# A recurrence joined to the block before it, its query multiplies divided between two engines, and two pieces of side work spread out

**Profiler page.** The page is one execution under the profiler, slowest core; times in us unless marked ns, Lnnn a source line. Parts: engine busy times, 40 slices in busy tenths (PEclk is TensorE's granted clock), DMA queues, the critical chain, the costliest instruction groups (busy, mean ns, idle before and its releaser), DMA issues. The chain is left out here.

```text
span 2774.7 us, 37638 instructions
## 1 busy us (share of the span) xinstructions
PE 2653.3 (96%) x13709; PEld 2236.2 (81%) x13709; DVE 1903.4 (69%) x3063; ACT 1060.7 (38%) x1691; POOL 1323.4 (48%) x622
## 2 busy tenths in 40 slices
PE   8999999999999999899898999998999889999997
PEld 7888887655788887678686899998999878888885
DVE  5446242787754445599655187778999779989887
ACT  4232321555242333242212133335666634444443
POOL 4444442112344445344143457773322367888783
PEclk9999999999999999998898999999999999999998
DMA  5444342113244444232002355557999999999994
GB/s 193 143 152 138 105 163 61 54 54 103 80 134 143 152 139 143 83 104 64 16 16 78 91 156 163 166 164 287 400 389 388 383 355 385 388 383 383 389 386 170
DMA packets 190333, 537.18 MB, mean 194 GB/s; under 512 B 14352, under 2 KB 96400, under 8 KB 170128
## 3 DMA queue, kind: packets, MB, share of 16 engines
q1 hardware_dynamic: 88112, 304.13, 33.3%
q0 software_dynamic: 18432, 134.23, 12.0%
q10 hardware_dynamic: 83680, 97.46, 10.2%
HBM read 480.19 MB, written 55.57 MB: 193 GB/s over the span
## 5 line engine op out<-in xcount | busy, mean ns | idle before, releaser
L358 POOL TENSOR_TENSOR ring_low<-ring,ring_high 128x1024 fp32r<-128x1024 f32 x323 | 800.6, 2480 | 1020.3 <-ACT ring_high L318 1015.4
L318 ACT ACTIVATE ring_high<-ring 128x1024 fp32r<-128x1024 f32 x354 | 373.9, 1057 | 648.8 <-PE ps L415 517.3
L413 PE MATMUL ps<-u,ring_high 128*128 128x512 f32 (+1 forms) x1520 | 572.2, 376 | 20.3 <-DVE u L520 9.4
L414 PE MATMUL ps<-u,ring_high 128*128 128x512 f32 (+1 forms) x1520 | 566.5, 373 | 0.0
L415 PE MATMUL ps<-u,ring_low 128*128 128x512 f32 (+1 forms) x1520 | 566.4, 373 | 0.0
L358 POOL TENSOR_TENSOR ring_low_more<-ring,ring_high_more 128x1024 fp32r<-128x1024 f32 x103 | 269.4, 2619 | 150.6 <-ACT ring_high_more L318 150.1
L413 PEld LDWEIGHTS ps<-u,ring_high 128*128 128x128 f32 x1520 | 287.3, 189 | 64.2 <-POOL ring_low L641 9.4
L414 PEld LDWEIGHTS ps<-u,ring_high 128*128 128x128 f32 x1520 | 287.4, 189 | 40.7 <-issue 1.4
L415 PEld LDWEIGHTS ps<-u,ring_low 128*128 128x128 f32 x1520 | 287.2, 189 | 40.1
L2795 POOL DMA_INDIRECT fetched_rows<-in_peer_uv,fetch_index x128 | 158.5, 1238 | 179.2 <-DVE ps L2815 138.0
L3414 DVE TENSOR_TENSOR expert_product<-group_acts,group_weights 128x384 f32<-128x384 f32 x128 | 167.0, 1305 | 66.5 <-issue 47.6
(11 more groups left out here) (465 smaller groups left out, 5238.7 us busy)
## 6 DMA issues: line engine op xcount, KB each, us to landing
ring<-in_peer_u SPq DMA_DIRECT2D x128, 512.0 KB, 4.6
ring<-in_peer_uv SPq DMA_DIRECT2D x128, 512.0 KB, 7.4
ring<-in_ffn_gu SPq DMA_DIRECT2D x88, 512.0 KB, 3.6
ada_weights<-in_ada_w SPq DMA_DIRECT2D x48, 512.0 KB, 3.9
ring<-in_ffn_down SPq DMA_DIRECT2D x48, 512.0 KB, 3.6
expert_acts<-kept_acts ACTq DMA_DIRECT2D x128, 192.0 KB, 5.2
expert_weights<-weight_stage ACTq DMA_DIRECT2D x24, 1024.0 KB, 9.0
group_acts<-expert_acts ACTq DMA_DIRECT2D x15, 1536.0 KB, 21.1
```

Of the source, the lines that this page charges most:

```text
L318: act.activation(k.highs[p], k.ring[:, s], ACT.Copy).then_inc(k.high_ready[p].sem, 1)
L358: pool.tensor_tensor(k.lows[p], k.ring[:, s], k.highs[p].bitcast(F32), ALU.subtract)\
L413: pe.matmul(out, k.highs[p][:, w], high, start=first, stop=False)
L414: pe.matmul(out, k.highs[p][:, w], low, start=False, stop=False)
```

**Old kernel.**

| | before |
| --- | --- |
| median of 3 runs | 2774.1 us (2771.65 to 2775.94) |
| profiled execution | 2776.33 us, span 2774.7 us |
| TensorE busy | 2653.3 us (96%) |
| VectorE busy | 1903.4 us (69%) |
| ScalarE busy | 1060.7 us (38%) |
| GpSimd busy | 1323.4 us (48%) |
| mean granted clock of TensorE | 0.976 |

**Computes.**

```python
# end of block one
h = h + 0.5 * swiglu(rmsnorm(h, norm_ffn2), ffn2_gate, ffn2_up, ffn2_down)
h = rmsnorm(h, norm_final)
# mixer of block two: the shift comes from the conditioning
u = rmsnorm(h, norm_mix_w) * (1 + sc1) + sh1
q, f_logit, i, g, s = split(u @ w_in)             # 4 x 512 columns and 512 for s
o_s5 = s5(s)                                      # y = gelu(...); y * sigmoid(y @ w_glu + b_glu)
# gated recurrence (hgrn), 4 heads of 128
f = lb + (1 - lb) * sigmoid(f_logit);  k = 1 - f;  q = silu(q) * 128 ** -0.5
# state[t] = f[t] * state[t-1] + k[t] (x) v[t];  o[t] = q[t] @ state[t]
o_hg = rmsnorm(o, gn_w) * silu(g)
h = h + gt1 * (concat(o_hg, o_s5) @ w_out)
```

**Change tried.** Four things are changed. The shift products of the four first weight tiles are done after tiles 0, 1 and 2 of the first iteration of the down projection, one, one and two of them, instead of all before the first tile of the second iteration; their four loads are issued ahead of the stream's own. The norm tiles on GpSimd come one after each chunk, from the second, instead of up to three after each iteration. The recurrence shares the block of the state-space layer, with semaphores in place of the block's end, and its last gating steps are interleaved so that the sigmoids run ahead; the transposes of the values come after level 0. At each level GpSimd multiplies three quarters of a half's queries, and VectorE the last quarter.

```diff
@@ Unshifted
-    def work(self, dve):
+    def work(self, dve, t):
         step = lambda ins: self.k.dve_steps.then(dve, ins)
-        dve.wait_ge(self.loaded.sem, 16 * SLOTS)
-        for n in range(SLOTS):
+        if t == 0:
+            dve.wait_ge(self.loaded.sem, 16 * SLOTS)
+        for n in ((0,), (1,), (2, 3), ())[t]:
             view = self.room[n][:].rearrange("p (a n) -> p a n", a=KD)
             step(dve.tensor_tensor(view, view, self.shift.unsqueeze(2).to_broadcast((P, KD, P)), ALU.mult))
             step(dve.tensor_reduce(self.rows[:, n], view.rearrange("p a n -> p n a"), AX.X, ALU.add))
@@ residual
-            stream.load(sp, (lambda i: under.load(sp, i)) if under is not None else None)
+            if under is not None:
+                under.load(sp)
+            stream.load(sp)
...
                     dve.wait_ge(k.tile_folded.sem, i * 4 + k.tile_folded.at(t + 1))
+                    if under is not None and i == 0:
+                        under.work(dve, t)
...
-                if under is not None and i == 1:
-                    under.work(dve)
                 add_tiles(i)
@@ acted_tiles
-        def norm_tiles(i):
-            for t in range(3 * i, min(3 * i + 3, KD)):
-                shifted.norm_tile(pool, t)
-
-        stream.split_low(pool, norm_tiles)
+        for c in range(1, tiles):
+            stream.low_chunk(pool, c // SLOTS, c % SLOTS)
+            if 2 <= c < KD + 2:
+                shifted.norm_tile(pool, c - 2)
...
-            if j < 3 and 3 * i + j < KD:
-                shifted.gain_tile(act, 3 * i + j)
+            if 4 * i + j < KD:
+                shifted.gain_tile(act, 4 * i + j)
@@ hgrn
-def hgrn(k, r):
+def hgrn(k, r, block, sigmoid):
...
-    with nc.Block() as block:
+    if True:
         @block.tensor
         def _(pe):
             def diagonal(g):
+                pe.wait_ge(sigmoid.sem, 2 * (g + 1))
+                pe.wait_ge(r.gated.sem, 1)
...
+            def turn_values():
+                for t in range(QT):
+                    for h in range(HEADS2):
+                        tr = pe.transpose(k.ps[:, t, h * P:(h + 1) * P], r.v[:, h, t * P:(t + 1) * P], k.ident[:])
+                    tr.then_inc(r.turned.sem, 1)
+
             diagonal(0)
             diagonal(1)
-            for t in range(QT):
-                for h in range(HEADS2):
-                    tr = pe.transpose(k.ps[:, t, h * P:(h + 1) * P], r.v[:, h, t * P:(t + 1) * P], k.ident[:])
-                tr.then_inc(r.turned.sem, 1)
+            pe.wait_ge(r.gated.sem, 2)
             for l in range(OWN):
                 for g in range(2):
                     score(l, g)
+                if l == 0:
+                    turn_values()
@@ hgrn, GpSimd
-                    query = r.flat_query[:, half * g:half * (g + 1)].rearrange("p (c two b) -> p c two b", two=2, b=b)[:, :, 1]
-                    decay = r.folds[l][:, (half >> l) * g:(half >> l) * (g + 1)].rearrange("p (c two) -> p c two", two=2)
-                    over = decay[:, :, 0].unsqueeze(2).to_broadcast((P, half // (2 * b), b))
+                    most, first = 3 * half // 4, half * g
+                    query = queries(r.flat_query[:, first:first + most], b)
+                    decay = r.folds[l][:, first >> l:(first + most) >> l].rearrange("p (c two) -> p c two", two=2)
+                    over = decay[:, :, 0].unsqueeze(2).to_broadcast((P, most // (2 * b), b))
                     pool.tensor_tensor(query, query, over, ALU.mult).then_inc(r.queried[g].sem, 1)
@@ hgrn, VectorE, in update(l, g)
                 dve.tensor_tensor(key, key, over(1), ALU.mult).then_inc(r.updated[g].sem, 1)
+                last = slice(half * g + 3 * half // 4, half * (g + 1))
+                query = queries(r.flat_query[:, last], b)
+                decay = r.folds[l][:, last.start >> l:last.stop >> l].rearrange("p (c two) -> p c two", two=2)
+                first = decay[:, :, 0].unsqueeze(2).to_broadcast((P, half // (8 * b), b))
+                dve.tensor_tensor(query, query, first, ALU.mult).then_inc(r.quarter[g].sem, 1)
@@ s5_chunks, ScalarE
+                def round_gated(m):
+                    act.wait_ge(mixed.sem, m + 1)
+                    act.activation(k.v.high[:, 4 + m], out[:, m], ACT.Copy).then_inc(rounded.sem, 1)
+
                 for m in range(4):
                     act.wait_ge(product.sem, m + 1)
                     act.activation(out[:, m], k.ps[:, 4 + m], ACT.Sigmoid, bias=k.vec("glu_b")[:, m:m + 1])\
                        .then_inc(gated.sem, 1)
-                    act.wait_ge(mixed.sem, m + 1)
-                    act.activation(k.v.high[:, 4 + m], out[:, m], ACT.Copy).then_inc(rounded.sem, 1)
+                    if m > 0:
+                        round_gated(m - 1)
+                round_gated(3)
```

More of the change, by code:

```diff
@@ L757, in wait_tile, with load @@
         pe.wait_ge(self.ready.sem, t + 1)
-    def load(self, sp, i):
+    def load(self, sp):
         pass
-    def work(self, dve):
+    def work(self, dve, t):
         pass
@@ L777, in __init__, with load, work @@
         self.scaled = Signal(ctx, k.nc, "first_tiles_scaled")
-    def load(self, sp, i):
-        if isinstance(i, int) and i > 0:
-            return
+    def load(self, sp):
         for n in range(SLOTS):
             sp.dma_start(self.room[n][:], self.weights[n]).then_inc(self.loaded.sem, 16)
-    def work(self, dve):
+    def work(self, dve, t):
         step = lambda ins: self.k.dve_steps.then(dve, ins)
-        dve.wait_ge(self.loaded.sem, 16 * SLOTS)
-        for n in range(SLOTS):
+        if t == 0:
+            dve.wait_ge(self.loaded.sem, 16 * SLOTS)
+        for n in ((0,), (1,), (2, 3), ())[t]:
             view = self.room[n][:].rearrange("p (a n) -> p a n", a=KD)
@@ L1176, in _ @@
     def _(pool):
-        def norm_tiles(i):
-            for t in range(3 * i, min(3 * i + 3, KD)):
-                shifted.norm_tile(pool, t)
-        stream.split_low(pool, norm_tiles)
+        for c in range(1, tiles):
+            stream.low_chunk(pool, c // SLOTS, c % SLOTS)
+            if 2 <= c < KD + 2:
+                shifted.norm_tile(pool, c - 2)
+        if stream.then:
+            stream.low_chunk(pool, stream.iters, 0)
     @block.tensor
@@ L2049, in __init__ @@
         sem = lambda name: Signal(ctx, k.nc, f"hg_{name}")
+        self.sigmoid = sem("glu_gate_ready")
+        self.gated, self.marked = sem("gates_ready"), sem("masks_marked")
         self.scored = sem("scored")
@@ L2052, in __init__ @@
         self.queried = [sem(f"queried{g}") for g in range(2)]
+        self.quarter = [sem(f"quarter_queried{g}") for g in range(2)]
         self.evacuated = sem("evacuated")
@@ L2075, in mark @@
                                     pattern=[[-2 * b, 64 // b], [0, b]], channel_multiplier=1))
-            step(pool.affine_select(out=view, in_=view, compare_op=ALU.is_ge, fill=0.0, base=b - 1,
-                                    pattern=[[2 * b, 64 // b], [0, b]], channel_multiplier=-1))
+            ins = pool.affine_select(out=view, in_=view, compare_op=ALU.is_ge, fill=0.0, base=b - 1,
+                                     pattern=[[2 * b, 64 // b], [0, b]], channel_multiplier=-1)
+            if l < OWN - 1:
+                step(ins)
+            else:
+                ins.then_inc(self.marked.sem, 1)
     def gates(self, dve):
@@ L2085, in gates @@
         step(ins)
-        dve.tensor_scalar(self.flat_key, self.folds[0], -1.0, 1.0, ALU.mult, ALU.add)
-        dve.tensor_tensor(self.query, self.q, self.f, ALU.mult)
+        dve.tensor_scalar(self.flat_key, self.folds[0], -1.0, 1.0, ALU.mult, ALU.add).then_inc(self.gated.sem, 1)
+        dve.tensor_tensor(self.query, self.q, self.f, ALU.mult).then_inc(self.gated.sem, 1)
         for l in range(LEVELS - 2):
@@ L2119, in score @@
                     pe.wait_ge(r.queried[g].sem, l)
+                    pe.wait_ge(r.quarter[g].sem, l)
                 if l >= 2:
@@ L2133, in score_tiles @@
                 pe.wait_ge(r.queried[g].sem, OWN)
+                pe.wait_ge(r.quarter[g].sem, OWN)
                 pe.wait_ge(r.evacuated.sem, unit(OWN - 2, g))
@@ L2143, in score_halves @@
                 pe.wait_ge(r.queried[g].sem, OWN + 1)
+                pe.wait_ge(r.quarter[g].sem, OWN + 1)
                 if g == 0:
@@ L2279, in _ @@
             diagonal(1)
+            dve.wait_ge(r.marked.sem, 1)
             for l in range(OWN):
@@ L2556, in s5_chunks @@
         done, skipped = sem("s5_tiles_multiplied"), sem("s5_skip_added")
-        acted, gated, product, mixed = (sem("glu_" + n) for n in ("gelu_ready", "gate_ready", "product_ready", "mixed"))
+        gated = recurrence.sigmoid
+        acted, product, mixed = (sem("glu_" + n) for n in ("gelu_ready", "product_ready", "mixed"))
         chunks = lambda ap: ap.rearrange("p (c s) -> p c s", s=SPAN)
@@ L2679, in _, with low_gated @@
                 recurrence.gates(dve)
+                def low_gated(m):
```

(9 more changed lines are left out.)

**After the run.** New time over old: 0.9887, so faster.

The kernel after the change takes 2743.43 us (median of 4 runs, 2739.73 to 2744.94) against 2774.94 us before in the same comparison: ratio 0.9887, 95% interval 0.9869 to 0.9904.

The account below looks back on a forecast made before the run. TensorE was taken to bound the dense stages, but other engines to end last where the change acts. Gains of 14.5 (down projection), 8 (recurrence) and 0.5 (quarter) summed to 23 us, so 2751 us, range 2743 to 2762.

Parts of the forecast that it names:

- The down projection: Second down projection: TensorE's 13.60 us wait shrinks to about 1 us, slow matmuls worth about 2 us go; 14.5 us.
- The reason that it gave for a possible loss: Four shift loads and GpSimd's spread norm tiles stall down stream and VectorE's coefficients beyond all gains: 2781 us, held unlikely.
- The norm tiles: Mixer's projection: spread tiles spare TensorE waits off the path, state-space stage awaiting VectorE's coefficients; 0 ± 2 us.
- The recurrence: Recurrence: joined block lets level 0 begin about 9 us sooner; transposes (1.91 us) still take TensorE's time; net 8 us.
- The quarter: Recurrence levels: moving a quarter to VectorE gains under 0.5 us; TensorE sets the pace, the extra multiply fits.

**Why the prediction was right or wrong.**

The main cause of the gain is a wait of TensorE in the second down projection, which the change removed. VectorE there did 12.8 us of side work before the first add of the second iteration; ScalarE waited for the add, GpSimd for ScalarE, and TensorE stood still 13.60 us. With the side work spread behind the tiles of the first iteration the wait is 0.83 us and the projection 15.2 us shorter, about half of the 31.5 us. With the products alone put back in their old place, their loads left early, the wait was 13.59 us again and the projection 15.3 us longer; that kernel took 2762.1 us against 2743.4. The forecast of 2751 us held within its range, at the edge of it: the gain was 31.5 us and not 23, and two of its four steps had the mechanism wrong, one of them at a price of 5.7 us.

- **The down projection: right.** The prediction had the wait shrink to about 1 us and about 2 us of slow matmuls behind it go, 14.5 us together; it was 15.2. TensorE's waits for a low part fell by 12.8 us, from 15.5 to 2.7, and the slow matmuls behind the long one (0.63 us each against 0.39, for about five us) are gone, which is the rest. The reason that it gave for a possible loss, that the four loads of 512 KB ahead of the stream would stall it and GpSimd's spread norm tiles VectorE's coefficients, did not come true: with only the products in their old place and the loads still ahead the projection took 129.7 us against 129.6 before, and the coefficients took 84.3 us instead of 88.8.
- **The norm tiles: wrong, and this is 5.7 of the 8.5 us by which the gain was underrated.** The prediction said that in the mixer's projection VectorE, busy 88.24 of 91 us with coefficients, sets when the state-space stage can go on, and that TensorE's waits there are off that path: 0, give or take 2 us. In fact TensorE is the path. It runs from its last wait in the projection through the first feed of the state-space layer, the last chunks and the second feed without a wait, and VectorE then waits 9.14 us for the second feed (7.89 us in the kernel after). So the two waits of TensorE for GpSimd, 4.4 us together, whose three norm tiles in a row delayed a low part, were on the path; with the tiles spread both are gone. Behind the longer of them, 2.77 us, seven matmuls took 0.63 us instead of 0.39, worth about 1.5 us more by the distance of their starts (0.43 us instead of 0.23); these are gone too. That makes 5.9 of the 6.2 us by which the stretch from the reciprocal at the end of the norm to the first feed fell (74.41 to 68.19 us). The mean granted clock over the stretch rose from 0.96 to 1.00, and half of that rise lies at its head, where the kernel before has eight slow matmuls that the kernel after has not. That half gained nothing: the kernel after waits 1.40 us for a low part 7 us further on, and the one with the products alone put back, which has the slow matmuls and not the wait, takes 67.88 us. From the last add of the down projection to the first skip add of the state-space layer, which comes behind the second feed, the time fell by 5.7 us, as 0.5 us were lost behind the first feed. With the norm tiles grouped again, all else as after, it came back: 180.1 us against 174.5.
- **The recurrence: near in its sum, in part by luck.** The prediction had level 0 begin 9 us sooner and took off 1.91 us for the transposes, which it called 8 us net; that is 7.1. With under 0.5 us for the quarter it came to 8.5, and 8.4 were measured for all. Counted from the first skip add, level 0 began 9.4 us sooner (after 23.8 us instead of 33.2), as was said; the levels, with the transposes in them, took 2.0 us longer (28.9 instead of 26.9). What lies behind the levels took 0.9 us less, which the prediction did not have: the norm products there ran 5.40 us instead of 6.66, at a granted clock of 0.68 instead of 0.54, and no run isolates why. The diagonal products started straight behind the gating's products and took 3.73 instead of 6.04 us. With the recurrence in its own block again level 0 began 4.4 us later, so the joined block is about half of the gain; the other half was not taken apart.
- **The quarter: no gain seen, and its reason wrong.** The prediction gave it under 0.5 us, because VectorE's extra multiply fits beside TensorE's pace. It does not: the units of a level went from 1.88 to 1.95 us each, because VectorE's key multiply grew from 0.69 to 1.2 us and VectorE, which no longer idles between units, became the slowest. With GpSimd given all queries again the pace was 1.88 us and the levels 0.9 us shorter; 1.05 us were lost behind them, and the total was 2745.5 us, no different from 2743.4 within what these runs can tell.
- **What is left.** Of the 31.5 us between the profiled spans, 15.2, 5.7 and 8.4 are these three stretches. The remaining 2.2 us lie before and behind them (1.1 us lost, 3.3 us gained). Of the 3.3 us, about 1.5 lie in the first tile of the next projection, whose first matmuls ran slow in the kernel before and not in the one after. Behind the three stretches nearly the same code took between 1326.1 and 1338.6 us in six kernels, so these 2.2 us are likely chance and not the change, but no run isolates it.

**What to carry to other kernels.**

A busy share, even 88 of 91 us, does not make an engine the path. Follow the two candidates to where they meet next and see which one waits there: here the row with 9.14 us of VectorE's idle time, one stage further on, told that TensorE's small waits upstream were on the path. And side work on an engine should be dealt out one piece per tile of the main stream; 12.8 us in one piece on VectorE held up three other engines, while with the same pieces between tiles TensorE's wait was 0.83 us.

**What the runs showed of the hardware.**

**VectorE's and GpSimd's multiplies hardly overlapped.** In the kernel after, GpSimd's multiply ran from 1374.36 for 0.91 us; VectorE's key multiply, begun at 1374.60, ended at 1375.81, 0.54 us after GpSimd's; where VectorE starts first it takes 0.69. In the kernel before, VectorE's began first (1402.43, 0.69 us), and GpSimd's of 512 elements, begun 0.05 us later, took 1.66 us. Either way the one that comes second pays. The prediction had read GpSimd's 1.6 us as its own need, but with 384 of the 512 elements it took 0.85, less than three quarters of that. Giving work from one to the other turned the order of the two around and moved the wait to VectorE. The Trainium skill's page SBUF — State Buffer says in "Who interferes with whom" that the port pair which the two engines share is an exclusive lock, that a VectorE instruction with two SBUF inputs contends with a GpSimd instruction that reads SBUF, and that the order of issue decides who blocks. The traces agree in both orders: the second multiply ended 0.54 us (VectorE's) or 1.02 us (GpSimd's) behind the first one's end.

**A wait of TensorE can cost more than itself, and its length alone does not tell whether.** Behind the wait of 2.77 us seven matmuls took 0.63 us, their starts 0.43 instead of 0.23 us apart, about the ratio of the two clock levels of 1.2 and 2.4 GHz; the granted clock over the slow ones was 0.53. Behind 13.60 us ten took 0.63 us, at 0.52. Behind the wait of 3.99 us for the block's end the diagonal products took 5.44 us instead of 3.73, at a granted clock of 0.68 instead of 1.00. Behind waits of 0.83 and 1.63 us no such matmuls are seen. But a wait of 1.79 us for VectorE's result was soon followed by seven of them in the kernel before, and one of 1.80 us at the same place by none in the kernel after. Behind the recurrence, 2.78 us were followed by one of 0.79 us and six of 0.63 in the kernel before, and 3.09 us by none in the kernel after. The kernel before:

```profile
1209.17 0.50 PE L413 MATMUL ps<-v,ring_high 128*128 128x512 f32 x1 [1.79 <-DVE v L707]
...
1210.41 0.63 PE L414 MATMUL ps<-v,ring_high 128*128 128x512 f32 x1
...
1445.52 0.79 PE L413 MATMUL ps<-v,ring_high 128*128 128x512 f32 x1 [2.78 <-PEq L2105]
1446.11 0.63 PE L414 MATMUL ps<-v,ring_high 128*128 128x512 f32 x1
```

The kernel after:

```profile
1195.02 0.50 PE L413 MATMUL ps<-v,ring_high 128*128 128x512 f32 x1 [1.80 <-DVE v L707]
...
1195.83 0.39 PE L413 MATMUL ps<-v,ring_high 128*128 128x512 f32 x1
...
1417.31 0.49 PE L413 MATMUL ps<-v,ring_high 128*128 128x512 f32 x1 [3.09 <-PEq L1982]
1417.64 0.39 PE L414 MATMUL ps<-v,ring_high 128*128 128x512 f32 x1
```

What decides it is open here. Each such run of slow matmuls cost some 1.5 to 2.5 us, by the distance of their starts.
